# Expert products with both row parts in one stationary, and sample attention in four strips

## The edit

Experts: the stationary of gate and up holds the 64 high and the 64 low row parts side by side. Two matmuls (with the weights' high and low parts) take the place of three, and their result has the contributions of the two row parts in the two halves of the partitions; ACT copies it out, and a new matmul with a 0/1 matrix (`fold`) adds the halves. The down product keeps three matmuls and is written to both halves of the partitions, columns 0 to 1023 in one and 1024 to 2047 in the other, in two PSUM banks that alternate by expert; ACT alone copies it out, and it is scattered in half rows. The rows of gate and up weights are dealt to partitions so that a partition's four rows of a piece are adjacent in memory (4 KB where it was 1 KB); the rows' columns and the router's weights follow. The order of ACT, DVE and PE work within an expert changes.

Sample attention: each KV head has its own strip of 32 partitions in the scores and in the result, and a value product takes 128 columns of one head. The compressed values of all sequences are formed once, ahead of the loop. ACT and DVE copy two heads' keys each. The scores of the next sequence are issued before the weights of this one are used.

```diff
-        y_sb = mem[0:CAP, SP0 + 8 * PIECE:SP0 + 8 * PIECE + D]
+        y_sb = mem[:, SP0 + 8 * PIECE:SP0 + 8 * PIECE + D // 2]
+        halves = mem[:, SP0 + 8 * PIECE + D // 2:SP0 + 8 * PIECE + D // 2 + 2 * ED]
...
-        XGW = KT * CAP + P - CAP
-        xgT = [rounded(f"xgT{b}", [P, 2, XGW], H0 + 2 * XGW * b) for b in range(2)]
+        xgT = [rounded(f"xgT{b}", [P, KT, 2, CAP], H0 + 2 * KT * CAP * b) for b in range(2)]
...
-        tpr = att[0:NH * DT, 2048:2048 + 584]
-        tpT = att[:, 3616:3616 + 256]
-        tpcT = att[0:NS, 4384:4384 + 192]
-        o_st = att[0:NH * DT, 1024:1024 + KVC]
-        qpad = att[:, 4640:4640 + 320]
-        vcs_st = att[0:NCB, 0:2 * KVC].rearrange("p (b c) -> p b c", b=2)
+        TW = 2 * 288 + KVH * NCB
+        tpr = att[:, 2048:2048 + 2 * TW].rearrange("p (b c) -> p b c", b=2)
+        tpT = att[:, 3616:3616 + 4 * P]
+        tpcT = att[0:NS, 4128:4128 + 3 * P]
+        o_st = att[:, 1024:1024 + P]
+        qpad = att[:, 0:DB * P].rearrange("p (n h c) -> p n h c", n=DB, h=KVH)
+        vc_all = att[0:KVH * NCB, 4640:4640 + DB * HD].rearrange("p (n d) -> p n d", n=DB)
...
-        hidT = sb("hidT", [P, 2, 2 * CAP + P - CAP], F32R)
+        hidT = sb("hidT", [P, 2, 2, 3 * CAP], F32R)
...
-            wg = a["w_gate"].rearrange("l e (k p) f -> p (l e) k f", p=P)
-            wu = a["w_up"].rearrange("l e (k p) f -> p (l e) k f", p=P)
+            wg = a["w_gate"].rearrange("l e (p k) f -> p (l e) k f", p=P)
+            wu = a["w_up"].rearrange("l e (p k) f -> p (l e) k f", p=P)
...
             def load_piece(e, q, done):
                 if q < 4:
-                    st = staging[q].rearrange("p (k c) -> p k c", k=4)
                     for c, view in enumerate((wg, wu)):
-                        sp.dma_start(st[:, :, c * ED:(c + 1) * ED],
-                                     view[:, ds(e, 1), 4 * q:4 * q + 4].rearrange("p a k f -> p (a k) f")).then_inc(done, 16)
+                        sp.dma_start(staging[q][:, c * 4 * ED:(c + 1) * 4 * ED],
+                                     view[:, ds(e, 1), 4 * q:4 * q + 4].rearrange("p a k f -> p (a k f)")).then_inc(done, 16)
...
+            def keys_in(i, b):
+                pages = pages_of(i, b)
+                apart(pool, s.kxT_full, i * 8 + 4 * (b - 1), s.pool_passed)
+                for u in range(2):
+                    pool.dma_start(kx[:, b, u], ks[:, ds(pages[u], 1)].rearrange("p a c -> p (a c)")).then_inc(kx_sems[b], 16)
+                pool.dma_start(kx[:, b, 2:4], kw[:, ds(i * 2 + b, 1)].rearrange("p a u c -> p (a u) c")).then_inc(kx_sems[b], 16)
...
+                    values_in(i, b)
+                    if not (isinstance(i, int) and i == DB // 2 - 1):
+                        keys_in(i + 1, b)
+
+            keys_in(0, 0)
+            keys_in(0, 1)
+            loop(pool, None, DB // 2, sequences, last=True)
...
-                pool.indirect_dma_start(out=ypair_d, out_offset=bass.IndirectOffsetOnAxis(ap=idx_out[:, 0:1], axis=0),
+                pool.indirect_dma_start(out=ypair_d.rearrange("n (h c) -> (n h) c", h=2), out_offset=bass.IndirectOffsetOnAxis(ap=idx_out[:, 0:1], axis=0),
                                         in_=y_sb, in_offset=None,
-                                        bounds_check=2 * TOK - 1, oob_is_err=False).then_inc(done, 16)
+                                        bounds_check=4 * TOK - 1, oob_is_err=False).then_inc(done, 16)
...
+            def keys_left(n):
+                for h in (2, 3):
+                    act.wait_ge(s.kxT_full, n * 4 + (h + 1))
+                    nc.scalar.copy(kxT[:, h], ps[:, 5 + h % 3]).then_inc(s.kx_ev_act, 1)
+
+            def sample_exps(n, b):
+                act.wait_ge(s.tsc_ready, n + 1)
+                st = stt[:, b]
+                for c, (in_, out) in enumerate(((ps[:, 0, 0:288], tpr[:, b, 0:288]), (ps[:, 1, 0:288], tpr[:, b, 288:576]),
+                                                (ps[:, 0, 288:320], tpr[:, b, 576:608]))):
+                    ins = A(out, in_, ACT.Exp, scale=SCALE, bias=st[:, 3 + c:4 + c], accum_out=st[:, 6 + c:7 + c])
+                ins.then_inc(s.tp_exp, 1)
+
+            keys_left(0)
+            sample_exps(0, 0)
+            keys_left(1)
...
                     act.wait_ge(s.tpt_full, n + 1)
                     after(act, s.tpv_done, n)
-                    nc.scalar.copy(tpT, ps[:, 2, 0:256]).then_inc(s.tpt_act, 1)
+                    nc.scalar.copy(tpT, ps[:, 2]).then_inc(s.tpt_act, 1)
+                    if not last:
+                        keys_left(n + 2)
+                    if not (last and b == 1):
+                        sample_exps(n + 1, 1 - b)
...
+            def y_leaves(e, b):
                 act.wait_ge(s.piece_used, before(e, 5) + 1)
                 after(act, s.y_out, e * 16)
-                nc.scalar.copy(y_sb[:, 0:1024].rearrange("p (n c) -> p n c", n=2), ps[0:CAP, 4:6]).then_inc(s.y_act, 1)
+                nc.scalar.copy(y_sb.rearrange("p (n c) -> p n c", n=2), ps[:, 4 + 2 * b:6 + 2 * b]).then_inc(s.y_act, 1)
+
+            def halves_left(bank, full, n, done):
+                act.wait_ge(full, n)
+                nc.scalar.copy(halves, ps[:, bank]).then_inc(done, 1)
...
-                    act.wait_ge(s.piece_used, 4 if first else e * 6 + 2)
+                    after(act, s.fold_done, e)
+                    halves_left(2 + b, s.piece_used, 4 if first else e * 6 + 2, s.fold_in)
+                    piece_hi(e, b, 2)
+                    piece_hi(e, b, 3)
+                    act.wait_ge(s.fold_done, e + 1)
                     after(act, s.hid_done, e)
                     A(hgate, ps[0:CAP, 2 + b, 0:ED], ACT.Silu).then_inc(s.hg_done, 1)
-                    piece_hi(e, b, 2)
-                    piece_hi(e, b, 3)
                     if not first:
-                        y_left(e - 1)
+                        y_leaves(e - 1, 1 - b)
                     piece_hi(e, b, 4)
+                    after(act, s.piece_used, e * 6)
+                    hidT_hi(2 + b, s.ht_done, e + 1, s.hidTh_done)
                     piece_hi(e, b, 5)
                     piece_hi(e, b, 6)
-                    after(act, s.piece_used, e * 6)
-                    hidT_hi(2 + b, s.ht_done, e + 1, s.hidTh_done)
+                    piece_hi(e, b, 7)
                     if not (isinstance(e, int) and e >= NE - 2):
                         rows_hi(b, s.xt_done, e + 3, s.xgh_done)
-                    piece_hi(e, b, 7)
...
+            for h in range(KVH):
+                V.tensor_copy(qpad[:, :, h, 0:GQ * DT].rearrange("p n (g t) -> p n g t", g=GQ),
+                              qT[:, GQ * h:GQ * h + GQ, SEQ:TOK].rearrange("p g (n t) -> p n g t", n=DB))
+            dve.wait_ge(s.vcs_full, 1)
+            V.tensor_copy(vc_all, ps[0:KVH * NCB, 2:4].rearrange("p a (n d) -> p (a n) d", d=HD)).then_inc(s.qp_ready, 1)
...
+                V.tensor_copy(o_st, ps[:, 4, 0:P]).then_inc(s.o_rows, 1)
...
+                    last = isinstance(i, int) and i == DB // 2 - 1
+                    if not (last and b == 1):
+                        sample_maxima(n + 1, 1 - b)
...
                         out_left(n - 1)
-                    if more:
-                        cmp_values_left(n + 1, 1 - b)
+                    dve.wait_ge(s.tpt_full, n + 1)
+                    after(dve, s.tpv_done, n)
+                    V.tensor_copy(tpcT[0:NS, 0:3 * P], ps[0:NS, 3, 0:3 * P]).then_inc(s.tpt_dve, 1)
+                    if not last:
+                        keys_left(n + 2)
+                    if not (last and b == 1):
+                        sample_weigh(n + 1, 1 - b)
+                    rows_left(n)
...
-            def y_right(e):
-                dve.wait_ge(s.piece_used, before(e, 5) + 1)
-                after(dve, s.y_out, e * 16)
-                V.tensor_copy(y_sb[:, 1024:2048].rearrange("p (n c) -> p n c", n=2), ps[0:CAP, 6:8]).then_inc(s.y_dve, 1)
...
+                    piece_lo(e, b, 2)
+                    piece_lo(e, b, 3)
                     dve.wait_ge(s.hg_done, e + 1)
                     after(dve, s.ht_done, e)
                     V.tensor_tensor(hid, hgate, ps[0:CAP, 2 + b, ED:2 * ED], ALU.mult).then_inc(s.hid_done, 1)
-                    piece_lo(e, b, 2)
-                    piece_lo(e, b, 3)
-                    if not (isinstance(e, int) and e == 0):
-                        y_right(e - 1)
                     piece_lo(e, b, 4)
+                    hidT_lo(2 + b, s.hidTh_done, e + 1, s.hidT_ready)
                     piece_lo(e, b, 5)
                     piece_lo(e, b, 6)
-                    hidT_lo(2 + b, s.hidTh_done, e + 1, s.hidT_ready)
+                    piece_lo(e, b, 7)
                     if not (isinstance(e, int) and e >= NE - 2):
                         rows_lo(b, s.xgh_done, e + 3, s.xgT_ready)
-                    piece_lo(e, b, 7)
...
+            def keys_T(n, b, heads):
+                for h in heads:
+                    if h == 3:
```

(174 more changed lines are left out.)

198 lines of the change are left out of this document (70 added, 128 removed).

## What the kernel has to compute

```python
z = einsum('btd,dc->btc', rmsnorm(x), w_in)          # 288 rows
a_out = u * spatial_mix(v)                            # chunked gMLP
o = attention(q, kv, pages)                           # compressed, selected, window branches
m = sigmoid(g_a) * (a_out @ w_pa) + sigmoid(g_b) * (o @ w_pb)
x = x + m @ w_o
# sample attention, for each of 8 sequences, 16 heads over 4 KV heads, 4 new rows:
s = einsum('bqhgd,bhqld->bhgql', q, kg) * SCALE       # 256 cached keys and the new ones
o_s = einsum('bhgql,bhqld->bqhgd', softmax(where(valid, s, NEG)), vg)
# experts: 32, of which each row takes 2
hid = silu(h @ w_gate[e]) * (h @ w_up[e])             # 2048 -> 256
y = (hid * gate) @ w_down[e]                          # 256 -> 2048
return rmsnorm(x + y, g_final)
```

## Where the time went without the edit

| | before |
|---|---|
| median of 3 runs | 2234.35 us (2232.66 to 2240.77) |
| the profiled execution | 2230.23 us, its span 2228.6 us |
| PE, PEld busy | 1968.7 us (88%), 1741.9 us (78%) |
| DVE, ACT, POOL busy | 1206.4 us (54%), 904.3 us (41%), 319.4 us (14%) |
| chain that ended last | PE 80%, DVE 8%, ACT 5%, issue 3%, DMA 3% |
| DMA packets | 326745, of which 304432 under 2 KB; 434.66 MB |

### Profiler output for the unedited kernel

The page is one execution under the profiler, slowest core; times in us unless marked ns, Lnnn a source line. Parts: engine busy times, 40 slices in busy tenths (PEclk is TensorE's granted clock), DMA queues, the critical chain, the costliest instruction groups (busy, mean ns, idle before and its releaser), DMA issues.

```text
span 2228.6 us, 32803 instructions
## 1 busy us (share of the span) xinstructions
PE 1968.7 (88%) x12519; PEld 1741.9 (78%) x12519; DVE 1206.4 (54%) x1254; ACT 904.3 (41%) x960; POOL 319.4 (14%) x254
## 2 busy tenths in 40 slices
PE   4998789799887999989999998974799999999991
PEld 4998579587443999989999998974577777777771
DVE  4342434465222346563335444335488888888874
ACT  3331023143112333233333333331477777777762
POOL 1000200100112100000000000001144444444330
PEclk8999899899898999999999999995899999999995
DMA  6455655400231744535555555553599999999984
GB/s 199 155 165 166 206 194 167 170 1 19 76 113 46 191 154 133 174 95 160 162 169 167 160 164 176 166 191 118 165 352 352 347 346 345 348 355 354 352 277 151
DMA packets 326745, 434.66 MB, mean 195 GB/s; under 512 B 17152, under 2 KB 304432, under 8 KB 314928
## 3 DMA queue, kind: packets, MB, share of 16 engines
q1 hardware_dynamic: 304096, 372.28, 51.1%
q0 software_dynamic: 14576, 47.05, 7.0%
q10 hardware_dynamic: 8000, 14.31, 2.0%
HBM read 432.37 MB, written 33.59 MB: 209 GB/s over the span
## 4 chain that ended last, share of the span: by engine, by line
PE 80%; DVE 8%; ACT 5%; issue 3%; DMA 3%; POOL 0%; ACTq 0%; SPq 0%; POOLq 0%; DVEq 0%
PE ps L1745 15%; PE ps L1747 15%; PE ps L1746 14%; PE ps L2067 7%; PE ps L2069 7%; PE ps L2068 7%; ACT split L955 3%; DVE split L1497 2%; PE ps L1955 2%; PE ps L1795 1%; PE ps L1926 1%; PE ps L1838 1%; PE ps L1695 1%; PE ps L1730 1%; PE ps L1956 1%
## 5 line engine op out<-in xcount | busy, mean ns | idle before, releaser
L1497 DVE TENSOR_TENSOR split<-mem,split 128x2048 fp32r<-128x2048 f32 x192 | 436.4, 2287 | 62.8 <-ACT split L955 62.6
L955 ACT CAST split<-mem 128x2048 fp32r<-128x2048 f32 x192 | 367.0, 1914 | 102.2 <-PE ps L2069 102.2
L1747 PE MATMUL ps<-h_hi,ring_lo 128*128 128x288 f32 x1024 | 305.3, 298 | 0.0
L1116 DVE TENSOR_TENSOR ring_lo<-mem,ring_hi 128x2048 fp32r<-128x2048 f32 x78 | 178.4, 2291 | 227.0 <-ACT ring_hi L721 225.2
L721 ACT CAST ring_hi<-mem 128x2048 fp32r<-128x2048 f32 x78 | 148.4, 1907 | 335.7 <-DMA mem<-in_w_in 258.4
L1747 PE MATMUL ps<-u_lo,ring_lo 128*128 128x288 f32 x896 | 267.6, 299 | 0.0
L2067 PE MATMUL ps<-split,xgT 128*128 128x512 f32 x512 | 201.4, 393 | 4.7 <-DVE xgT L1599 4.7
L2069 PE MATMUL ps<-split,xgT 128*128 128x512 f32 x512 | 200.8, 392 | 0.0
L2068 PE MATMUL ps<-split,xgT 128*128 128x512 f32 x512 | 200.7, 392 | 0.0
L1745 PE MATMUL ps<-u_lo,ring_hi 128*128 128x288 f32 x608 | 183.2, 301 | 14.4 <-DVE ring_lo L1116 11.5
L1747 PEld LDWEIGHTS ps<-h_hi,ring_lo 128*128 128x128 f32 x1024 | 194.6, 190 | 0.0
(11 more groups left out here) (363 smaller groups left out, 4188.0 us busy)
## 6 DMA issues: line engine op xcount, KB each, us to landing
mem<-in_w_in SPq DMA_DIRECT2D x104, 1024.0 KB, 5.2
mem<-in_w_gate SPq DMA_DIRECT2D x128, 512.0 KB, 6.0
mem<-in_w_up SPq DMA_DIRECT2D x128, 512.0 KB, 8.6
mem<-in_w_down SPq DMA_DIRECT2D x64, 1024.0 KB, 8.9
mem<-in_w_pa SPq DMA_DIRECT2D x16, 1024.0 KB, 5.3
mem<-in_w_pb SPq DMA_DIRECT2D x16, 1024.0 KB, 5.3
mem<-in_w_o SPq DMA_DIRECT2D x16, 1024.0 KB, 5.4
xt<-in_cache_k_cmp POOLq DMA_DIRECT2D x16, 256.0 KB, 3.8
```

The source lines that it names most:

```text
L955: nc.scalar.copy(split[slot][:, 0], staging[q]).then_inc(done, 1)
L1116: ins = V.tensor_tensor(ring_lo[:, u, k], ring[:, u, k], hi[:].bitcast(F32), ALU.subtract)
L1497: V.tensor_tensor(split[slot][:, 1], staging[q], split[slot][:, 0].bitcast(F32), ALU.subtract).then_inc(done, 1)
L1747: ins = M(out, ring_lo[:, u, k, cols], hi[:, x, :], start=False, stop=(x == KT - 1))
```

## Expected

The prediction took PE to bound the experts, with the DMA close behind, and to fill nearly all of the sample attention. 2234 - 50 (experts) - 62 (sample attention) = 2122 us, taken as 2125 for stalls, range 2075 to 2175.

## On the chip

Run time went down by 6.9%.

The kernel after takes 2082.24 us in the median of 4 runs (2080.29 to 2089.07), the kernel before 2236.75 us (2232.66 to 2240.77, 4 runs). The ratio is 0.9314, with a 95% interval of 0.9299 to 0.9329. The profiled execution of after is the slowest of its four runs (2089.07 us, span 2087.3 us), and that of before (2230.23 us, span 2228.6 us) was faster than each of the four, so the traces show 141.3 us of the 154.5 us.

A forecast was written before the change was run, and what follows sets the result against it.

The forecast's parts named there:

- Experts, forecast 50 us: Expert stage: fewer gate and up matmuls, saving stopped by the DMA; 18.7 to 17.1 us per expert, about 50 us.
- The rate of the transfers: Expert stage: gate and up weights in 4 KB instead of 1 KB runs raise 357 GB/s to 385 to 400.
- 6.7 MB per expert: Expert stage: bytes moved per expert, taken as 18.7 us x 357 GB/s.
- PE's floor: Expert stage: 16 matmuls fewer (3.7 us), one fold more (about 0.9 us), PE busy falls to about 15.5 us.
- Sample attention, forecast 62 us: Sample attention: 8 us less per sequence, 64 in all, about 2 us coming back.
- values: Sample attention: value products in four strips overlap in part, 3.5 us per sequence instead of 7.2.
- all scores: Sample attention, per sequence: wide scores 1.7 us instead of 3.8, small score products about 1 us dearer.
- compressed values: Sample attention: 1.88 us per sequence, hoisted out for all eight sequences at once.
- softmax wait: Sample attention: exposed wait of 2.5 us per sequence, mostly hidden after the change.
- the many small score products: Sample attention: small score products about 1 us dearer per sequence for their number.
- The way to the other side: Experts: fold adds an exposed 3 us chain each; sample strips do not overlap; near 2300 us, chance of slower 0.03.
- What came back: Sample attention: about 2 us lost again in the slower start and the wider copies.

## Looking back

### Why the direction was right and the size too small

The time fell by 154.5 us (2236.75 to 2082.24), forecast were 2125 us and a gain of about 110. The main cause of the outcome is the sample attention, whose stage went from 172.5 to 72.5 us in the traces, and most of that is one thing: products of the four heads in separate 32-column strips run at the same time. With values and scores issued head by head, the same matmuls in the same strips, the kernel took 2145.96 us, 63.7 us more, and the stage 133.8 us. The second cause is the expert stage, 52.7 us shorter, which stopped at the rate of the transfers.

**Experts, forecast 50 us: right, with its mechanism.** The forecast was that PE bounds the stage before (PE busy 18.01 of 18.7 us) with the DMA close behind, that 16 matmuls fewer and one more, which adds the two row parts (the fold), bring PE to about 15.5 us, and that the transfers then hold an expert at 17.1 us. Measured are 18.71 us per expert before and 17.25 after. Neither part brings the gain alone. With the new stationaries but runs of 1 KB an expert took 18.55 us and the kernel 2120.32 us, as the transfers gave no more than 352 GB/s with the queue of weights busy for 99.8% of the time; with runs of 4 KB but the old products it took 18.73 us and the kernel 2239.62 us against 2237.8, since PE was still the bound. Together, 1.46 us x 31 = 45 us, and 7 us more come from the shorter way from the first expert matmul to the first down product (31.3 us before, 24.0 after, and 23.6 with the new products and runs of 1 KB). With 28 of the 32 experts' down weights loaded by half and all engine work kept, the kernel took 2048.19 us and an expert 15.97 us with PE busy throughout, so the transfers do set the 17.25 us.

**The rate of the transfers, estimated 385 to 400 GB/s: a little high, and made good by luck.** It was 378 GB/s over 300 us at a DMA share of 1.02. The forecast also took 6.7 MB per expert, from the 357 GB/s of a single window of 18.7 us; over 300 us the rate before was 348 GB/s, which is 6.5 MB, and 378 GB/s x 17.25 us is 6.5 MB too. With its own bytes and the measured rate the forecast would have been 17.7 us and not 17.1; the two errors cancel. PE's floor was put at 15.5 us, though its terms (18.01 - 3.7 + 0.9) give 15.2; measured are 16.0 us. That did not touch the sum, as the transfers are slower than PE.

**Sample attention, forecast 62 us: mechanism right, size too small.** The forecast lay inside its range, but this is the step that was mis-sized: a sequence went from 20.15 to 6.68 us, 13.5 us, where 8 were forecast. Term by term (the last column is the kernel after with values and scores issued head by head):

| us per sequence | before | forecast | after | head by head |
|---|---|---|---|---|
| values | 7.17 | 3.5 | 2.07 | 7.04 |
| all scores | 5.2 | 4.1 | 1.58 | 4.78 |
| compressed values | 1.8 | 0 | 0 | 0 |
| key and weight transposes, output transpose, softmax wait | 6.0 | about 4 | 3.03 | 3.12 |

The forecast took the strips to overlap "in part", by half; against the same matmuls issued head by head they run 7.04 / 2.07 = 3.4 times as fast, with four strips. It also charged the many small score products 1 us for their number, though they overlap like the wide ones: all scores together are 3.0 times as fast as head by head. These two terms are 1.4 and 2.5 us of the 5.5 us per sequence that were missed. The last row is about 1 us more, where the softmax wait of 2.5 us is all but gone (the waits of PE that the profile gives for after are 0.2 us here) and the other terms shrank a little. The last half us is in the adding up: the forecast's terms come to about 8.5 us, not 8.

The column of before was also not read for the clock. Seven of its eight sequences ran in part at the lower granted clock after the softmax wait (0.92 over this one, 1.00 after). The one that kept the upper clock took 18.79 us and not 20.15, its compressed values 0.97 us and not 1.8. With the wait hidden that came back too, an estimated 1.4 us per sequence (20.15 - 18.79), and no term of the forecast had it.

**The way to the other side** was an exposed chain of 3 us per expert through the fold, with strips that do not overlap. Neither came: with the transfers eased PE was busy for 16.0 of 16.0 us, so the chain through the fold does not show in the pace.

**What came back** was put at 2 us in the sample stage. It was about 7: eight sequences of 20.1 us would have lost 107 us at the new 6.7 (both are means of seven sequences), and the stage lost 100. Not forecast were 4.1 us in the norm ahead of the router, which pays for the new order of the rows: DVE's pass took 3750 ns instead of 2347 ns, in the chain.

What the runs leave open is how the 38.7 us of the sample stage that are not the overlap's divide between the compressed values, the early scores and the shared key copies: no run took one of them back. As an estimate from the rows, the compressed values are 0.97 x 8 = 8 us at the upper clock, the softmax waits up to 2.5 x 8 = 20 us, and the lower clock 1.4 x 7 = 10 us.

### What to carry to other kernels

When a small product uses a quarter of TensorE's columns, give each head or group its own strip of 32 output partitions and issue the strips in turn; with the same placement but the heads issued one after the other, 61.3 us of the gain were gone. Where two resources stand within some per cent of each other (here PE set 18.71 us per expert and the transfers alone allowed 18.55), price a change as the least of what both allow: the faster transfers alone brought nothing to the pace, the fewer matmuls alone 0.16 us, both together 1.46 us. A DMA share of 1.0 says that the transfers are near their limit, not that they are the bound; ask what ends the waits of the engine that takes the data, and compare landing times. When a short wait is hidden, look at the granted clock behind it in the old trace: the matmuls that follow may be dear for that reason alone.

### What the runs showed of the hardware that was not expected

Four strips of 32 columns gave 3.4 times the rate for products of 128 columns (56 matmuls in 2.07 us against 7.04), with float32 as two matmul instructions per product. Products of 32 columns overlapped as well: 16 of their matmuls start within 0.15 us (586.34 to 586.49), head by head they take 4 x 0.12 us. The Trainium skill, in "TensorE: Matmul & The Clock Gate", Part 3 (Packing small matmuls), states 2.38 times for three column tiles of 32 at 512 columns; this case's traces agree in kind, and show it for four strips.

The length of a contiguous run mattered above 1 KB: 352 GB/s with mostly 1 KB runs and 378 GB/s with 4 KB and longer ones, both over 300 us at a DMA share above 1 (1.05 and 1.02). The Trainium skill, in "DMA: Bandwidth & Descriptors", Specifications, puts the least transfer for line rate at 512 B; here runs of 1 KB were 7% short of what longer ones gave, so the measurement decides.

A DMA share over 1 was seen both where the transfers were the bound (1.02 at 378 GB/s after) and where they were not (1.04 at 348 GB/s before, with ACT's split waiting for PE). There they were not far from it: 352 GB/s was the most that the same 1 KB runs gave, and with 4 KB runs the old products moved 349 GB/s at a share of 0.96 in the same time.

In the old sample attention PE waited 1.7 to 2.8 us per sequence, and behind seven of the eight waits the granted clock fell: 0.62 over the 4.5 us from 643.2, against 1.00 over the 4.5 us from 624.5 in the sequence that kept it. The wait that the profile gives ahead of both is 2.52 us, so these rows do not say what decides it.
